# Residual stream of a decoder layer kept feature-major: norms by a matrix of ones, output projection and MLP over three token blocks, last norm beside the last down step

### What is the reference?

```python
def _rmsnorm(x, w):                     # over the 2048 features of a token
    xf = x.astype(jnp.float32)
    y = xf * lax.rsqrt(jnp.mean(xf * xf, axis=-1, keepdims=True) + EPS)
    return (y * w.astype(jnp.float32)).astype(x.dtype)

# one layer, D_MODEL 2048, D_FF 8192
h = _rmsnorm(x, norm_pre_mix)
proj = h @ w_in                         # q, k, v (1024 each), gate 1024, a, b (8 each), u 1024
# q, k, v: causal conv of width 4, SiLU; chunked gated delta rule over 8 heads x 128 -> o_a
# u: trailing window means minus token, per-group map -> o_b
mix = jnp.concatenate([o_a, o_b], axis=-1) @ w_out
x = x + _rmsnorm(mix, norm_post_mix)
hm = _rmsnorm(x, norm_pre_mlp)
ff = jnp.square(jax.nn.relu(hm @ w_up)) @ w_down
x = x + _rmsnorm(ff, norm_post_mlp)
```

### Which lines change?

- x arrives, and y leaves, feature-major (`xp`, `xm`, `y_main`, `y_mid` are `[128, 16, tokens]`). No transposes are left in the norms. The sum of squares over features comes from matmuls with a 128x128 matrix of ones as stationary operand, which leave the sum of each token on all 128 partitions; ACT makes the reciprocal root over a whole `128 x tokens` tile; DVE scales with `scalar_tensor_tensor`, one per 128 features.
- Prefix norm: 4 groups of 256 tokens (2 MB each) instead of 8 tiles; main norm 4 groups of 260. Each has two x buffers; group g's load waits for the `hT` of group g-2. `ab` becomes one batch of matmuls placed among the projections.
- The four q halo units move behind the eight k and v units. Weight buffers: 4 instead of 2 (issue once unit i-4 is done).
- Out, up and down work on three token blocks of 347, 347 and 346 columns (`BLK`), weights stationary, tokens moving, results feature-major. A w_down unit is now 512 columns (2 MB). PSUM: 5 rotating banks for these, 3 for the sums.
- Mid norm: by block, in pieces of 2x128 features, spread over DVE, POOL (which now adds x, between its weight DMAs), ACT and PE; up of G = 0 runs block by block behind it. Order of the MLP: up(0), then up(G+1), down(G).
- Down of G = 7 runs block by block; the last norm of a block runs beside the down step of the next, in pieces of 4x128 features; POOL adds the even pieces, DVE the odd ones.

```diff
+BLK = ((0, 347), (347, 347), (694, 346))
-    for u in range(4):
-        proj_unit(0, u, [(1008, 16, 0, "halo")], True)
     for kind in (1, 2):
         for u in range(4):
             proj_unit(kind, u, [(0, 512, 0, "n"), (512, 512, 512, "lastpre")], True)
+    for u in range(4):
+        proj_unit(0, u, [(1008, 16, 0, "halo")], True)
...
+    ups(0)
+    for G in range(7):
+        ups(G + 1)
+        downs(G)
+    downs(7)
...
+            def norm(g0, w):                                   # PE
+                for g in range(g0, g0 + 4):
+                    e.wait_ge(n_sq, g + 1)
+                    if g >= 2:
+                        e.wait_ge(n_ms, g - 1)
+                    for kc in range(16):
+                        ins = e.matmul(out=pb[6 + g % 2][:, 0:w], lhsT=onesb[:], rhs=nsq[g % 2][:, kc * w:(kc + 1) * w], start=(kc == 0), stop=(kc == 15))
+                    ins.then_inc(n_ss, 1)
+                e.wait_ge(n_ms, g0 + 4)
...
+            def ff(s, src, kn, cols):                          # PE, out, up and down
+                c0, n = BLK[s["b"]]
+                for kc in range(kn):
+                    ins = e.matmul(out=pb[b["pb"]][:, 0:n], lhsT=wbuf[s["unit"] % 4][:, kc * cols + s["j"] * 128:kc * cols + (s["j"] + 1) * 128],
+                                   rhs=src[:, kc, c0:c0 + n], start=(kc == 0), stop=(kc == kn - 1))
...
+            mid_ss(0)
+            for i, s in enumerate(UP[:24]):
+                if s["fc"] == 0:
+                    e.wait_ge(z_h, s["b"] + 1)
+                ff(s, hT, 16, 256)
+                if i == 1:
+                    mid_ss(1)
+                if i == 8:
+                    mid_ss(2)
...
+            for b in range(3):                                 # DVE
+                e.wait_ge(o_ss, b + 1)
+                ms(b)
+            mid_scale(0)
+            mid_scale(1)
+            mid_h(0)
+            mid_scale(2)
+            mid_h(1)
+            mid_h(2)
...
+            for s in DOWN[336:]:                               # DVE, down of G = 7
+                down(s)
+                b, f = s["b"], s["f"]
+                if b and f == 5:
+                    end_ms(b - 1)
+                if b and f in (6, 8, 10, 12):
+                    end_piece(b - 1, (f - 6) // 2)
+            end_ms(2)
+            for p in range(4):
+                end_piece(2, p)
...
+            for s in OUT:                                      # ACT
+                e.wait_ge(mm, s["bank"] + 1)
+                e.activation(out=blk(ffa, s["f"], s["b"]), in_=src, func=AF.Copy).then_inc(o_ev, 1)
+                e.activation(out=blk(hT, s["f"], s["b"]), in_=src, func=AF.Square).then_inc(o_ev, 1)
...
+            for b in range(3):                                 # ACT, mid norm
+                for p in range(8):
+                    e.wait_ge(z_ad, b * 8 + p + 1)
+                    e.activation(out=hT[:, 2 * p:2 * p + 2, c0:c0 + n], in_=ffa[:, 2 * p:2 * p + 2, c0:c0 + n], func=AF.Square).then_inc(z_sq, 1)
+                    if b == 2:
+                        relu(UP[p])
+                rsqrt(b, 3 + b)
...
+            for b in range(3):                                 # POOL, mid norm
+                for p in range(8):
+                    e.wait_ge(z_st, q + 1)
+                    e.wait_ge(z_x[q % 3], 16 * (q // 3 + 1))
+                    e.tensor_tensor(out=fv, in0=fv, in1=xrs[q % 3][:, 0:2 * n].rearrange("p (f t) -> p f t", f=2), op=ALU.add).then_inc(z_ad, 1)
```

More of the change, by code:

```diff
@@ L30 @@
 PV_GDNOUT = 136
-PV = 137
+PV_POSTMIX = 137
+PV_POSTMLP = 153
+PV = 169
 H2 = (0, 1)
@@ L140, in tables @@
         s["dv1"] = n
+    user, k = {}, 0
+    for b in banks:
+        if b["st"] in ("proj", "u", "gate"):
+            b["pb"] = b["idx"] % NBP
+            fam = "in"
+        else:
+            b["pb"] = k % 5
+            k += 1
+            fam = "ff"
+        b["prev"] = user.get((fam, b["pb"]))
+        user[fam, b["pb"]] = b["idx"]
     return units, banks, proj, gate, ust, out, up, down, marks
@@ L401, in tok @@
                 if s["new"]:
[L402 to L404 removed]
+                    e.wait_ge(w_d[s["unit"] % 4], 16 * (s["unit"] // 4 + 1))
+                b = BANKS[s["bank"]]
+                sm, c = bank_free(b["prev"])
                 e.wait_ge(sm, c)
                 r = rows_of(s["t"])
+                for kc in range(16):
+                    ins = e.matmul(out=pb[b["pb"]][0:r, 0:256], lhsT=hT[:, kc, s["t"] * 128:s["t"] * 128 + r],
+                                   rhs=wbuf[s["unit"] % 4][:, kc * 256:(kc + 1) * 256], start=(kc == 0), stop=(kc == 15))
@@ new lines, in _, with mid_ss @@
+            for s in OUT:
+                ff(s, mxa, 16, 256)
+                if s["b"] == 2 and s["f"] >= 2:
+                    out_ss(s["f"] - 2)
+            out_ss(14)
+            out_ss(15)
+            def mid_ss(b):
+                c0, n = BLK[b]
+                e.wait_ge(z_ms, b + 1)
+                for p in range(8):
+                    e.wait_ge(z_sq, b * 8 + p + 1)
+                    for k in H2:
+                        ins = e.matmul(out=pb[5 + b][:, 0:n], lhsT=onesb[:], rhs=hT[:, 2 * p + k, c0:c0 + n], start=(p == 0 and k == 0),
+                                       stop=(p == 7 and k == 1))
+                ins.then_inc(z_ss, 1)
@@ new lines, in end_ss @@
+            def end_ss(b, f):
+                n = BLK[b][1]
+                e.wait_ge(y_sq, b * 16 + f + 1)
+                e.matmul(out=pb[5 + b][:, 0:n], lhsT=onesb[:], rhs=fsq[:, f, 0:n], start=(f == 0), stop=(f == 15)).then_inc(y_on, 1)
+            e.wait_ge(f_sq, 192)
+            for i, s in enumerate(DOWN[336:]):
+                ff(s, upT[1], 8, 512)
+                if i >= 3:
+                    end_ss((i - 3) // 16, (i - 3) % 16)
+            for i in range(45, 48):
+                end_ss(i // 16, i % 16)
@@ new lines, in _ @@
+            for b in range(3):
+                c0, n = BLK[b]
+                for p in range(8):
+                    e.wait_ge(z_ad, b * 8 + p + 1)
[3 more added lines that the diff above has]
+                rsqrt(b, 3 + b)
+            for s in UP[8:]:
+                relu(s)
+            for s in DOWN[336:]:
+                b, f, n = s["b"], s["f"], BLK[s["b"]][1]
+                e.wait_ge(f_dn, BANKS[s["bank"]]["i"] + 1)
+                if b:
+                    e.wait_ge(y_on, (b - 1) * 16 + f + 1)
+                e.activation(out=fsq[:, f, 0:n], in_=blk(ffa, f, b), func=AF.Square).then_inc(y_sq, 1)
+                if b and f == 5:
+                    rsqrt(b - 1, 6 + b - 1)
@@ new lines, in _ @@
+            for i in range(nfirst, len(UNITS)):
+                load(i)
+            for b in range(3):
+                c0, n = BLK[b]
+                for p in (0, 2):
+                    q = b * 4 + p
+                    fv = ffa[:, 4 * p:4 * p + 4, c0:c0 + n]
+                    e.wait_ge(y_st, q + 1)
+                    e.wait_ge(y_x[q % 6], 16 * (q // 6 + 1))
+                    e.tensor_tensor(out=fv, in0=fv, in1=x1r[q % 6][:, 0:4 * n].rearrange("p (f t) -> p f t", f=4), op=ALU.add).then_inc(y_adp, 1)
```

630 lines of the change are left out of this document (335 added, 295 removed).

### Where does the old version spend its time?

How to read it: one execution, slowest core, us unless ns; L and a number is a source line. 1 busy time by engine, 2 the same in 40 slices (tenths; PEclk the granted TensorE clock), 3 DMA queues, 4 the chain that set the end, 5 groups by cost and what they waited for, 6 DMA issues and landing times.

```text
span 3118.0 us, 49023 instructions; the slowest of 8 cores (3074.8 to 3118.0 us)
## 1 busy us (share of the span) xinstructions
PE 2245.7 (72%) x18182; PEld 1581.8 (51%) x18182; DVE 1334.6 (43%) x2672; ACT 814.4 (26%) x1837; POOL 147.3 (5%) x159
## 2 busy tenths in 40 slices
PE   2685666489886455655562951899999999999990
PEld 2334565344552345554561841476674766656570
DVE  4584555678614455555333025132231322223245
ACT  3353444455521233434200223101001010000102
POOL 1000000000000000000000000000000000000000
PEclk9996877689997687776755975899999998879995
DMA  6775001237553301000247554454555645455536
GB/s 145 105 110 77 15 15 35 83 62 109 96 81 58 73 18 35 18 18 21 65 132 221 68 100 146 66 72 59 70 63 63 74 58 65 48 62 61 69 48 205
DMA packets 334783, 232.93 MB, mean 75 GB/s; under 512 B 60084, under 2 KB 316404, under 8 KB 327974
## 3 DMA queue, kind: packets, MB, share of 16 engines
q0 software_dynamic: 226528, 113.85, 30.3%
q1 hardware_dynamic: 108025, 115.96, 13.1%
HBM read 300.43 MB, written 44.50 MB: 111 GB/s over the span
## 4 chain that ended last, share of the span: by engine, by line
PE 53%; DVE 18%; DMA 13%; issue 8%; ACT 7%; DVEq 1%; SPq 0%; ACTq 0%; POOLq 0%
PE pb L408 20%; PE pb L395 18%; DVE arena L795 3%; DMA wbuf<-w_up 3%; PE pb L504 2%; PE pb L679 2%; DMA xt<-xall 2%; PE pb L458 2%; DVE arena L904 2%; DVE arena L760 2%; DMA xt<-y_mid 1%; PE pb L459 1%; DMA sc_gate<-arena 1%; DVE arena L1000 1%; PE pb L505 1%
## 5 line engine op out<-in xcount | busy, mean ns | idle before, releaser
L395 PE MATMUL pb<-hT,wbuf 128*128 128x512 bf16 (+1 forms) x5376 | 867.2, 319 | 89.3 <-DMA wbuf<-w_in 54.4
L408 PE MATMUL pb<-wbuf,arena 128*128 128x256 bf16 (+1 forms) x5760 | 665.1, 278 | 41.7 <-DMA arena<-sc_mixT 30.9
L395 PEld LDWEIGHTS pb<-hT,wbuf 128*128 128x128 bf16 x5376 | 408.2, 99 | 552.4 <-issue 195.2
L408 PEld LDWEIGHTS pb<-wbuf,arena 128*128 128x128 bf16 (+1 forms) x5760 | 556.8, 99 | 148.3 <-issue 72.3
L1155 DVE TENSOR_TENSOR arena<-arena,pb 128x256 f32<-128x256 f32 (+1 forms) x504 | 211.5, 420 | 265.7 <-PE pb L408 265.6
L1430 ACT ACTIVATE arena<-pb 128x512 bf16<-128x512 f32 (+1 forms) x192 | 81.2, 458 | 929.0 <-PE pb L395 929.0
L1142 DVE TENSOR_TENSOR arena<-arena 128x512 bf16<-128x512 bf16 (+1 forms) x192 | 59.5, 337 | 471.4 <-ACT arena L1430 471.3
L795 DVE SCALAR_TENSOR_TENSOR arena<-arena,pvec_sb 128x512 f32<-128x512 f32 x240 | 180.3, 751 | 25.8 <-DVE arena L795 0.9
L904 DVE CAST arena<-pb 128x512 bf16<-128x512 f32 x192 | 124.7, 684 | 57.2 <-PE pb L487 56.6
L504 PE MATMUL pb<-arena 128*128 128x128 bf16 x768 | 109.2, 223 | 45.5 <-DVE arena L904 44.7
L504 PEld LDWEIGHTS pb<-arena 128*128 128x128 bf16 x768 | 74.9, 99 | 68.8 <-issue 58.3
(11 more groups left out here) (258 smaller groups left out, 2716.8 us busy)
## 6 DMA issues: line engine op xcount, KB each, us to landing
wbuf<-w_in POOLq DMA_DIRECT2D x36, 1024.0 KB, 10.9
wbuf<-w_up POOLq DMA_DIRECT2D x32, 1024.0 KB, 11.4
wbuf<-w_down POOLq DMA_DIRECT2D x64, 512.0 KB, 5.9
xt<-xall SPq DMA_DIRECT2D x24, 1024.0 KB, 8.8
wbuf<-w_out POOLq DMA_DIRECT2D x8, 1024.0 KB, 9.5
o_gdn_s<-arena SPq DMA_DIRECT2D x4, 2048.0 KB, 10.2
y_mid<-arena SPq DMA_DIRECT2D x8, 1024.0 KB, 5.9
xt<-y_mid SPq DMA_DIRECT2D x8, 1024.0 KB, 6.6
```

The costliest lines, as they stand in the source:

```text
L395: ins = e.matmul(out=pb[b % 8][:, 0:s["n"]], lhsT=wbuf[s["unit"] % 2][:, kc * 256 + s["j"] * 128:kc * 256 + (s["j"] + 1) * 128], rhs=hT[:, ...
L408: ins = e.matmul(out=pb[b % 8][0:r, 0:256], lhsT=src[:, kc, s["t"] * 128:s["t"] * 128 + r], rhs=wbuf[s["unit"] % 2][:, kc * 256:(kc + 1) * ...
```

### How fast was the old version?

| | us |
|---|---|
| median of 2 runs | 3091.86 (3087.7 and 3096.01) |
| profiled execution, its own time | 3120.16 |
| span of the profiled execution (core 3, the slowest) | 3118.0 |
| spans of the 8 cores | 3074.8 to 3118.0 |
| PE busy | 2245.7 (72%), 18182 matmuls |
| DVE busy / ACT busy / POOL busy | 1334.6 / 814.4 / 147.3 |

### What did the forecast say?

The prediction took PE to bound the MLP, with DVE and PE both near the bound in the projections. Its terms +6 +8 -7 -86 -125 -57 = -261 took 3092 to 2831; it predicted 2830 us, range 2770 to 2910.

### Faster or slower?

Run time went down by 7.6%.

The changed kernel takes 2858 us: its time over that of the kernel before is 0.924 (95% interval 0.922 to 0.926), and the profiled execution took 2857.8 us with a span of 2856.3. (The plain median over all 11 of its runs is 2900.9 us, because in 6 of them one die ran at a lower clock and they took 2900.9 to 2971.9; every comparison here leaves such runs out.) The prediction was 2830, range 2770 to 2910: faster as forecast, inside the range, and 28 us too low.

What follows compares the result with a forecast made beforehand.

Steps and rivals of the forecast that it cites:

- +6: Prefix norm and projections: chunk 0 starts at 264 us, before 257.4; 6 us more, bounds -10 and +20.
- +8: Main norm: PE starts at 65.5 us and DVE's conv at 74; 8 us more, bounds +2 and +14.
- -7: Out: 768 + 48 matmuls at 0.149 us, 121.6 plus 1.5, before 130; 7 us less.
- So up starts at 30: Mid norm: up starts 30 us after out's last ones matmul, with POOL's adds of x fitting below DVE's scales.
- (c): Rival: norms give less back, mid norm 63, end 40, prefix +20, main +14, total 2883 us; chance 0.2.
- about +4: Mid norm: block 0's store ahead of block 2's x loads delays that block's sum, holding PE and ACT about 4 us.
- the wait for w_up goes: MLP: with four buffers a 2 MB unit is due every 14.3 us and lands every 8.4, ending the wait.
- -125: MLP: 347-column matmuls at 149 ns, 768 per G, turn 1042 us into 915 plus 2; 125 less against the median.
- 27 for 84: Last norm: 27 us from the last matmul to the end where it was 84; 57 less, bounds 20 to 40.
- (a): Rival: pauseless out and MLP on eight cores get clock 0.81, +165 to +240, 3000 to 3070 us; chance 0.08.
- (b): Rival: odd-column operands read at half rate, block 1's matmuls cost 149 ns more each, +346, 3176 us; chance 0.04.
- (d): Rival: a new stall in every G, from five banks or weight loads, 10 us each, +80, 2910 us; chance 0.06.

Runs made afterwards that it cites:

- e6: The changed kernel with the first weight loads held behind the prefix x groups; ratio to the kernel before 0.921.
- e1: The changed kernel with all additions of x in the mid and last norm moved from POOL to DVE; ratio to the kernel before 0.9207.
- e8: e1 with `mid_h(0)` behind only two of block 1's eight pieces, and `mid_h(1)` likewise in block 2; ratio to the kernel before 0.9247.
- e5: The changed kernel with the `y_mid` stores of blocks 0 and 1 issued behind block 2's loads of x; ratio to the kernel before 0.9249.
- e7: The changed kernel with the last norm of all three blocks wholly after down(7); ratio to the kernel before 0.93.
- e10: e9 with all three `y_mid` stores issued from ACT's queue after each block's squares; ratio to the kernel before 0.9238.
- e12: e9 with the fourth w_up unit of G = 0 loaded only after block 0's eight adds; no ratio, best run 2850.0 us.
- e9: The changed kernel with the edits of e1 and e6 together; ratio to the kernel before 0.9184.

### Why was the prediction nearly right?

- **Prefix, "+6", chunk 0 at 264.** Measured +3.8, 261.6; but two of its steps missed and met. Group 0 was to land at 19 and landed at 32.6, group 2 at 67 and landed at 63.6, and PE began k and v at 92.8 for 104. With its 3.5 us a bank and `ab` it was through at 208.9 for 220, and the tail of 16-token units then took 52.7 us for 44: DVE's conv (L881) was behind, and on core 0 PE waited up to 3.8 us for each of six halo banks, which ACT had not copied out, before it waited for weights as forecast. The two misses nearly cancel. e6 shows that the part with x is on the path.
- **Main norm, "+8".** +5.3, inside its bounds. PE's first projection came 57.8 us after chunk 7 (65.5 forecast, 60.7 before) and DVE's first conv at 65.1 (74 forecast, 67.5 before), so the norm itself lost nothing; the stretch behind it, up to chunk 8, is 8 us longer, with `ab` in it, which the prediction took to be hidden. That is argued from the stages; no experiment took it apart.
- **Out, "-7".** -6.7.
- **"So up starts at 30".** This is the step that failed most: 49.3. The prices of one add (1.6, measured 1.41 alone) and one scale (0.55, measured 0.57) held; the overlap did not. The sum let eight adds of POOL run below DVE's scales at no cost ("have to fit below"), and they run one after the other. On core 0 DVE's first 32 scales ended 21.6 us after out for 19.8, but the sum of block 0 let it go on only at 31.7, and the 16 of `mid_h(0)` took 16.1 us for 8.8; on core 5 the 32 scales alone took 35.2. Rival (c) had this mechanism ("if POOL's adds take 3.2 us ... another 20"), and its size for the gap, 42 instead of 30, was even short. e1 and e8 add to it: with the adds on DVE the gap is the same, and an earlier `mid_h(0)` is given back in up(0).
- **"about +4" for the store, +4.8 for the ones matmuls, +4 for the clock.** up(0) until up(1) takes 69.7 us: 57.2 at the predicted price and 12.8 by these three, 70.0. That the sum agrees is partly luck. The ones matmuls and the clock are about as priced (2.1 to 4.6 us over the cores are lost at the lower clock), but PE never waits for the sum of block 2 that the store was to hold up. It waits 2.3 to 3.5 us for `mid_h(1)` and, where "the wait for w_up goes" was forecast, up to 5.1 us for the first unit of up(1) (3.6 on core 0, 12.1 in e5); that forecast holds in the steady part only.
- **Matmul at 149 ns, "-125".** 147.5 ns, so the steady part is 793.7 for 801 + 2: 9 us better than summed. Five banks cover the latency, no wait appears in 685 us.
- **down(7).** The other miss: 384 x 0.149 = 57.2 was taken, 76.1 measured. The 48 ones matmuls (7 us) were left out of the sum, and the runs of scales between DVE's adds stop PE for 3 to 4 us at a time (13 us, e7). The prediction saw DVE trail by 6 us and let nobody wait for it.
- **Last norm, "27 for 84".** 28.0 for 84.0, again with two misses that cancel: the first scale comes 6.8 us after the last matmul (8.5 forecast), the scales and adds take 16.6 (12 forecast, and again POOL's adds hold the scales up), the last store 4.4 (6 forecast).

Together: +19 in the gap, +19 in down(7), -9 in the steady part, -2 in the prefix, -3 in the main norm and projections, the rest within 1 us each: the 25 between -261 and -236. So the time fell into the range with one overlap and one term wrong by 19 us each. The outer bounds of the prediction's sum don't come out of its own terms, either: they give 2777 and 2902 where it has 2760 and 2915; the range and the forecast don't hang on it.

The rivals: (a), the clock at 0.81 over out and MLP, didn't come in the executions compared: the profiled one has 0.98 in out of core 0 and 1.00 from 2020 to 2690 us on all eight cores. (b), the odd start, is excluded by 2.37 us a bank. (c) was right for the mid norm (+19 for +20) and wrong for the rest (end 28 for 40, prefix +4 and main +5). (d), a stall in every G, is absent. On the clock, the Trainium skill's rule (TensorE: Matmul & The Clock Gate, "Seeing it yourself") would have had 0.81 here; the trace of this execution shows 1.00.

### What carries over to other kernels?

Work given to POOL beside DVE's two-input operations isn't free on either side; price both as if they ran one after the other, and only then look at who waits. When a norm is laid beside a matmul stage, cut its vector work into pieces shorter than the bank rotation allows (five banks of 1.3 us here), since a longer piece stopped PE three times here for 3.0 to 3.8 us and cost it its clock after two of them. And a transfer moved off one path lands beside another: in four of these experiments (e5, e8, e10, e12) the wait only changed its place, and only holding back weights that nobody waited for yet (e6, and with it e9) gave time.
